# A two-layer streaming encoder: feed-forward turns interleaved, meta tokens left out of the last layer, meta merges packed into one bank

### What does this kernel compute?

```python
def hybrid_layer(x, ...):
    h = rms_norm(x, norm1_g)
    proj = h @ w_in
    q, k, v, u, gate_pre = jnp.split(proj, [512, 1024, 1536, 2048], axis=-1)
    g_pool, g_sb = jnp.split(jax.nn.sigmoid(gate_pre + b_gate), 2, axis=-1)
    a = pool_mixer(u, pool_mix, pool_scale)       # trailing means minus the token, a map per group
    s = stick_breaking_attention(q, k, v)         # 8 heads of 64, strictly causal, no softmax
    merged = g_pool * (a @ w_branch_pool) + g_sb * (s @ w_branch_sb)
    x = x + merged @ w_out
    gt, up = jnp.split(rms_norm(x, norm2_g) @ w_ffn_in, 2, axis=-1)    # 1024 -> 2 x 2816
    return x + (jax.nn.silu(gt) * up) @ w_ffn_out

# 16 meta tokens are put ahead of the 2048 tokens; two layers; a last norm; the meta tokens are dropped
hcat = jnp.concatenate([meta, x], axis=1)
for layer in range(2):
    hcat = hybrid_layer(hcat, ...)
return rms_norm(hcat, final_norm_g)[:, 16:]
```

### Which lines change?

- Feed-forward, TensorE's order: the first input pair (fc = 0) of the next turn comes before the output matmuls of this one. The sums of a norm come after the second pair of a turn, wait for each squared chunk by itself, and tile 4's sums come after the first pair of the feed-forward. ScalarE and VectorE follow the same order, and VectorE spreads the eight scaled chunks of a norm over the pairs.
- Feed-forward, meta tile: the input products of all hidden channels of a slab go to one bank, with one silu and one VectorE product; the eight output chunks go to one bank with one addition.
- Last layer: tile 0 has no queries, attention block, merge, output projection or feed-forward. Its keys, values and pool inputs remain.
- Meta merges: the two fills of an item become one, "gm", with four groups of columns in one bank, two sigmoids and one product.
- Projections of the pool inputs of the next tile stand between the bands and mixes of a tile.
- The last tile's output gets its own space, so that VectorE waits for no store.

```diff
+ORDER_LAST = [1, 2, 3, 4]
...
+        self.tiles = ORDER if l + 1 < DEPTH else ORDER_LAST
+        self.units = [(kb, hp) for kb in range(0 if 0 in self.tiles else 1, 17) for hp in range(4)]
...
+            early += [(t, ('band', i, 0)), (t, ('band', i, 1))] + following[0:1]
+            early += [(t / 2, ('mix', i, 0)), (t, ('band', i, 2)), (t / 2, ('mix', i, 1)), (t, ('band', i, 3))]
+            early += following[1:2] + [(t / 2, ('mix', i, 2))] + following[2:3] + [(t / 2, ('mix', i, 3))] + following[3:4]
...
+        late = [(0.6 if i == 0 else 1.73 if (half, i) == ('gb', 4) else 2.6, (half, n, i))
+                for tiles in ((1, 0, 2), (4, 3)) for n in range(8) for i in tiles if i in self.tiles
+                for half in (('ga', 'gb') if i > 0 else ('gm',))]
...
             def norm_sums(l, i, tag):
-                pe.wait_ge(act_done, ('sq', tag, i, 7))
-                b = next_bank()
+                b = next_bank(('sum', tag, i))
                 for kc in range(8):
+                    pe.wait_ge(act_done, ('sq', tag, i, kc))
...
+            def ffn_piece(l, j, i, fc):
...
+                b = next_bank(('fi', l, j, i))
+                for gu in range(2):
+                    for f in range(nfc):
+                        for kc in range(8):
+                            o_ = wib + kc * stride + gu * (stride // 2) + f * 128
+                            c = (gu * 4 + f) * 16
+                            ins = e.matmul(PS(b, c, c + 16), lhsT=MIX[:, o_:o_ + 128], rhs=H(kc, t0, t1),
+                                           start=kc == 0, stop=kc == 7)
+                ins.then_inc(*mm_done.event(('fi', l, j, i, 0, 1)))
+                freed_by[b] = (dve_done, ('fa', l, j, i, 0))
...
+            def ffn(l):
+                turns = [(j, i) for j in range(6) for i in PLANS[l].tiles]
+                ffn_piece(l, 0, 1, 0)
+                norm_sums(l, 4, ('n1', l))
+                for t, (j, i) in enumerate(turns):
+                    for fc in range(1, FFN_SLABS[j][1] if i > 0 else 1):
+                        ffn_piece(l, j, i, fc)
+                        if fc == 1 and j == 5 and PLANS[l].prev[i] is not None:
+                            after = [PLANS[l].prev[i]] if PLANS[l].prev[i] > 0 else [3, 0]
+                            for p in after:
+                                norm_sums(l, p, ('n2', l))
+                    if t + 1 < len(turns):
+                        ffn_piece(l, *turns[t + 1], 0)
+                    ffn_down(l, j, i, t % 2)
...
             def squares(l, i, tag, x_key):
-                act.wait_ge(dve_done, x_key)
...
                 for kc in range(8):
-                    e.activation(out=BW[:, kc * 512:kc * 512 + t1 - t0], in_=X(kc, t0, t1),
+                    act.wait_ge(dve_done, x_key + (kc if tag[0] == 'n1' or i > 0 else 7,))
+                    e.activation(out=squared(tag, i, kc), in_=X(kc, t0, t1),
                                  func=AF.Square).then_inc(*act_done.event(('sq', tag, i, kc)))
...
+            def meta_gates(l, n):
...
+                act.wait_ge(mm_done, ('bs', l, n, 0))
...
+                for h in range(2):
+                    bc = PC_BG + l * 16 + 8 * h + n
+                    ins = e.activation(out=half((n, 0), 0, kept)[:, 16 * h:16 * h + 16], in_=PS(6, 16 * h, 16 * h + 16),
+                                       func=AF.Sigmoid, bias=PRM[:, bc:bc + 1])
...
+                        if j == 5 and p is not None:
+                            after_ffn(l, p if p > 0 else 3, {1: range(3), 2: range(3, 6), 3: range(6, 8)}[fc])
+                            if p == 0 and fc == 3:
+                                after_ffn(l, 0, range(8))
+                    if t + 1 < len(turns):
+                        gated_up(l, *turns[t + 1], 0, (t + 1) % 2)
+                    down_added(l, j, i)
```

More of the change, by code:

```diff
@@ L107, in att_chunks @@
     return [(k, min(k + w, n)) for k in range(0, n, w)]
[L110 to L151, removed]
@@ L185, in build_once @@
+PLANS = [Plan(l) for l in range(DEPTH)]
+def build_once(tables, strict):
     nc = bass.Bass("TRN2", target_bir_lowering=False)
@@ L274, in wt, with half @@
             return FB[:, o:o + kbs * nq].rearrange("p (k t) -> p k t", t=nq)
-        def half(item, h):
+        def half(item, h, kept):
             n, i = item
@@ L291, in half, with merged @@
             return CST[:, 576:576 + 1024].bitcast(F32)
-        def merged(item):
-            r = KEPT.index(item) % 3
+        def merged(item, kept):
+            r = kept.index(item) % 3
             if r == 2:
@@ L302, in merged, with squared, scale_of, log_of @@
             return FB[:, o:o + 512]
+        def squared(tag, i, kc):
+            if tag[0] == 'n2' and i == 0:
+                return BW[:, 4096 + kc * 16:4112 + kc * 16]
+            return BW[:, kc * 512:kc * 512 + TT[i][1] - TT[i][0]]
+        def scale_of(tag, i):
+            if tag[0] == 'n2' and i == 0:
+                return BW[:, 5120:5152].bitcast(F32)
+            return FW[:, 512:512 + TT[i][1] - TT[i][0]]
+        def log_of(tag, i):
+            if tag[0] == 'n2' and i == 0:
+                return BW[:, 5152:5184].bitcast(F32)
+            return FW[:, 0:TT[i][1] - TT[i][0]]
+        def Y(i, kc):
+            if i < 4:
+                return BW[:, 4096 + kc % 4 * 1024:5120 + kc % 4 * 1024].bitcast(F32)
+            return Ht[:, kc * 1024:kc * 1024 + 1024].bitcast(F32)
         def MG(n, i):
@@ L362, in proj_fm @@
                 pe.wait_ge(dve_done, ('h1', l, i, 7))
-                b = next_bank(only)
+                b = next_bank((kind, l, i, m), only)
                 for kc in range(8):
@@ L375, in proj_tok @@
                 pe.wait_ge(dve_done, ('h1', l, tile_of(kb), 7))
-                b = next_bank(only)
+                b = next_bank((kind, l, kb), only)
                 for kc in range(8):
@@ L420, in att_z @@
             def att_z(l, s):
-                u, k0, k1, first, last, _ = STEPS[s]
-                kb, hp = UNITS[u]
+                u, k0, k1, first, last, _ = PLANS[l].steps[s]
+                kb, hp = PLANS[l].units[u]
                 q0, q1 = KB[kb]
@@ L509, in half_b, with meta_item @@
                 freed_by[6] = (dve_done, ('bs', l, n, i))
+            def meta_item(l, n):
+                t0, t1 = TT[0]
+                k = PLANS[l].slab[n, 0]
+                off = k % 2 * GATE_N
+                pe.wait_ge(gate_in[k % 2], (l, k))
+                pe.wait_ge(act_done, ('a', l, 0, 3))
+                pe.wait_ge(act_done, ('o', l, PLANS[l].unit[0, 3]))
+                bank(6)
+                for c, first, count in ((0, 0, 8), (16, 1024, 8), (32, 2048, 4), (48, 2560, 4)):
+                    for kc in range(count):
+                        o_ = off + first + kc * 128
+                        moving = H(kc, t0, t1) if count == 8 else mixv(A0 if c == 32 else Q0, kc, t0, t1)
+                        ins = e.matmul(PS(6, c, c + 16), lhsT=WB[:, o_:o_ + 128], rhs=moving,
+                                       start=kc == 0, stop=kc == count - 1)
+                ins.then_inc(*mm_done.event(('bs', l, n, 0)))
+                freed_by[6] = (dve_done, ('bs', l, n, 0))
@@ L511, in attention @@
             def attention(l):
+                steps, fill_bank, units = PLANS[l].steps, PLANS[l].fill_bank, len(PLANS[l].units)
                 att_z(l, 0)
                 att_z(l, 1)
-                for s in range(len(STEPS)):
-                    u, k0, k1, first, last, fills = STEPS[s]
+                for s in range(len(steps)):
+                    u, k0, k1, first, last, fills = steps[s]
                     for kind, a, b in fills:
                         if kind in ('q', 'k'):
-                            proj_fm(l, a, b, kind, only=FILL_BANK[kind, a, b])
+                            proj_fm(l, a, b, kind, only=fill_bank[kind, a, b])
@@ L525, in attention @@
                         elif kind == 'ga':
                             half_a(l, a, b)
+                        elif kind == 'gm':
+                            meta_item(l, a)
                         else:
                             half_b(l, a, b)
-                    if s == AV_STEP[u] and u >= LAG:
+                    if s == PLANS[l].av_step[u] and u >= LAG:
                         att_av(l, u - LAG)
-                    if s + 2 < len(STEPS):
+                    if s + 2 < len(steps):
@@ L615, in _ @@
                 for i in (3, 0):
-                    for m in range(4):
+                    for m in range(4 if i in PLANS[l].tiles else 0):
                         proj_fm(l, i, m, 'q')
@@ L625, in _ @@
                 last_branch(l)
-                for i in ORDER[1:]:
+                for i in PLANS[l].tiles[1:]:
                     out_proj(l, i)
[L628 to L634, removed]
+                    norm_sums(l, PLANS[l].prev[i], ('n1', l))
+                ffn(l)
             norm_sums(DEPTH - 1, 4, ('n2', DEPTH - 1))
@@ L735, in attention @@
```

(77 more changed lines are left out.)

451 lines of the change are left out of this document (239 added, 212 removed).

### What did one profiled run look like?

How to read it: one execution, slowest core, us unless ns; L and a number is a source line. 1 busy time by engine, 2 the same in 40 slices (tenths; PEclk the granted TensorE clock), 3 DMA queues, 4 the chain that set the end, 5 groups by cost and what they waited for, 6 DMA issues and landing times.

```text
span 2455.6 us, 36708 instructions; the slowest of 8 cores (2432.8 to 2455.6 us)
## 1 busy us (share of the span) xinstructions
PE 2034.9 (83%) x13015; PEld 939.0 (38%) x13224; DVE 1258.5 (51%) x1417; ACT 784.8 (32%) x1375; POOL 660.9 (27%) x443
## 2 busy tenths in 40 slices
PE   4698788892978999999697878889568899999985
PEld 1344333441434444444343333334233444444432
DVE  2255577895453433443434546779825433333343
ACT  3356544561221111111334564456403111111133
POOL 0054566685200000000004446668820000000000
PEclk9899888995989999999799998999778999999997
DMA  9044567899913023030143446779895303303011
GB/s 205 19 77 83 96 119 138 145 171 143 230 28 52 9 44 52 9 61 35 70 95 57 83 83 119 129 123 177 140 226 99 52 1 52 52 1 52 1 69 69
DMA packets 413936, 212.76 MB, mean 87 GB/s; under 512 B 332992, under 2 KB 382272, under 8 KB 413760
## 3 DMA queue, kind: packets, MB, share of 16 engines
q1 hardware_dynamic: 363344, 134.76, 26.9%
q0 software_dynamic: 50416, 75.65, 19.1%
HBM read 183.05 MB, written 23.20 MB: 84 GB/s over the span
## 4 chain that ended last, share of the span: by engine, by line
PE 73%; DMA 7%; issue 6%; DVE 5%; ACT 4%; SPq 3%; POOL 1%; DVEq 0%; ACTq 0%; POOLq 0%
PE psb L581 26%; PE psb L593 12%; PE psb L379 5%; PE psb L476 5%; PE psb L497 4%; PE psb L367 4%; PE psb L562 3%; PE psb L460 3%; DMA X<-xT 3%; PE psb L433 3%; PE psb L483 2%; SPq L1187 2%; DMA FB<-FB 2%; PE psb L506 2%; PE psb L345 2%
## 5 line engine op out<-in xcount | busy, mean ns | idle before, releaser
L922 DVE TENSOR_TENSOR_SCAN X<-X,psb 128x144 f32<-128x144 f32 (+16 forms) x272 | 620.2, 2309 | 169.8 <-ACT X L743 165.8
L581 PE MATMUL psb<-H,MIX 128*128 128x512 bf16 (+1 forms) x3432 | 651.5, 344 | 36.8 <-DVE X L974 32.6
L1073 POOL TENSOR_TENSOR X<-X 16x16 bf16<-16x16 f32 (+16 forms) x204 | 390.8, 1919 | 312.5 <-DVE X L922 228.1
L581 PEld LDWEIGHTS psb<-H,MIX 128*128 128x128 bf16 x3520 | 300.4, 99 | 381.5 <-issue 62.9
L962 DVE TENSOR_TENSOR MIX<-FB,psb 128x512 bf16<-128x512 f32 (+1 forms) x220 | 128.2, 584 | 502.1 <-PE psb L581 458.6
L593 PE MATMUL psb<-MIX 128*128 128x512 bf16 (+1 forms) x1760 | 322.6, 337 | 56.9 <-DVE MIX L962 54.1
L796 ACT ACTIVATE FB<-psb 128x512 f32<-128x512 f32 (+1 forms) x220 | 112.4, 514 | 796.8 <-PE psb L581 782.9
L974 DVE TENSOR_TENSOR X<-X,psb 128x512 f32<-128x512 f32 (+1 forms) x480 | 271.1, 583 | 109.4 <-PE psb L593 108.4
L743 ACT ACTIVATE X<-psb 128x800 f32<-128x800 f32 (+10 forms) x360 | 290.9, 827 | 73.4 <-PE psb L433 39.0
L593 PEld LDWEIGHTS psb<-MIX 128*128 128x128 bf16 x1760 | 145.0, 98 | 234.3 <-issue 78.4
L1102 POOL DMA_DIRECT2D MIX<-w_ffn_in x24 | 21.3, 890 | 752.1 <-PE psb L593 740.7
(11 more groups left out here) (98 smaller groups left out, 1474.4 us busy)
## 6 DMA issues: line engine op xcount, KB each, us to landing
WB<-w_gates POOLq DMA_DIRECT2D x32, 768.0 KB, 7.7
MIX<-w_ffn_in POOLq DMA_DIRECT2D x20, 1024.0 KB, 12.7
X<-xT SPq DMA_DIRECT2D x8, 2048.0 KB, 27.6
MIX<-w_ffn_out POOLq DMA_DIRECT2D x10, 1024.0 KB, 18.4
x_spill<-X SPq DMA_DIRECT2D x4, 2048.0 KB, 7.3
X<-x_spill SPq DMA_DIRECT2D x4, 2048.0 KB, 25.0
yT<-FB SPq DMA_DIRECT2D x32, 256.0 KB, 2.2
MIX<-merged SPq DMA_DIRECT2D x6, 1024.0 KB, 17.7
```

What stands on the lines that cost most here:

```text
L581: ins = e.matmul(PS(b[gu], 0, N), lhsT=MIX[:, o_:o_ + 128], rhs=H(kc, t0, t1), start=kc == 0, stop=kc == 7)
L922: e.tensor_tensor_scan(out=left, data0=left, data1=PS(7, 0, 1, 0, nq).to_broadcast([nq, n]), initial=1.0, op0=ALU.mult, op1=ALU.add).then_ ...
L1073: e.tensor_tensor(out=weights(u, hh, nq)[:, 0:n], in0=stick(u, nq)[:, hh, 0:n], in1=stick(u, nq)[:, hh, 1:n + 1], op=ALU.subtract).then_in ...
```

### How long did it take before?

| | us |
|---|---|
| timed runs, lowest | 2472.54 |
| timed runs, median of three | 2572.3 |
| timed runs, highest | 2726.29 |
| the profiled execution | 2457.16 |
| its span, slowest core | 2455.6 |
| TensorE matmuls busy | 2034.9 (83%) |
| VectorE busy | 1258.5 (51%) |
| ScalarE busy | 784.8 (32%) |
| GpSimd busy | 660.9 (27%) |
| chain that ended last, TensorE's share | 73% |

### Faster or slower?

Change in run time: -9.9%.

The changed kernel takes 2226.16 us (median of 9 runs, lowest 2218.51) against 2476.44 us (median of 10, lowest 2459.95). The ratio is 0.9008, 95% interval 0.8968 to 0.9048, so 9.9% less time, or about 244 us. (In some executions the cores of one die run slower; the ratio leaves them out, the medians above do not.)

A forecast was written before the change was run, and what follows sets the result against it. TensorE was taken to bound the kernel in the feed-forward, about 1,050 us of the span. Savings of 75 + 25 + 20 + 15 + 10 = 145 us from 2457 us gave 2312 us; the forecast was set at 2320 us, 2265 to 2380.

The forecast's parts named there:

- Waits of the feed-forward: Feed-forward input and output matmuls: pair ahead and packed meta columns remove about 75 of 93.7 us of TensorE idling.
- norm sums, 25 of 39.3 us: TensorE's norm sums wait 39.3 us for squares and square roots; chunk by chunk, behind a next-tile pair, 25 us saved.
- Meta merges, 15 of 46.7 us: Attention: meta gates idle TensorE 32.1 and 14.6 us; other waits remain there, so only 15 us counted as saved.
- All else in attention and the last layer's meta work there, 10 us: Last layer's meta query block, queries and output projection, plus projections placed between bands and mixes: 10 us saved.
- Meta turns left out of the last layer: Last layer's feed-forward: output matmuls start 21.9 us apart, 25.6 around a meta turn; 3.7 us per 5.5 slabs, 20 us.
- The strongest way to end slower: Feed-forward: TensorE waits every turn, clock sinks 0.98 to 0.81, 1,050 us stretches by 220, about 2530 us; slower by over 2%: 0.02.

### Why was the prediction wrong: right path in the feed-forward, attention counted at a third, slow matmuls left out?

The forecast was 2320 us (2265 to 2380), from a sum of 145 us saved. The direction and the bound were right: TensorE sets the end of the feed-forward, and taking its waits away shortened the kernel. The size was not: 2226 us, 228 us less by the spans of the two profiles. Two steps failed. Of the waits for meta gates in attention the prediction counted only a third, as TensorE would meet other waits there, and so gave attention, with the last layer's meta work in it, 15 + 10 = 25 us where the medians of the eight cores show 24.5 + 49.4 = 74 us. And it put at nothing that TensorE's matmuls ran slower behind the waits, which was some 27 us (an estimate, below).

**The main cause of the gain is the new order of the feed-forward.** With the first input pair of the next turn no longer ahead of the output matmuls, the changed kernel took 2303 us instead of 2225, 78 us more; with the norms done in a lump as well, 2341 us, 116 us more. This is nearly half of the 244 us that the ratio gives, and in the first layer it is nearly all that the feed-forward and its output projection gained (61.3 of 65.6 us, medians of the eight cores). Most of the rest is the 16 meta tokens: packing their merges in the first layer gave 24 us, leaving them out of the last layer 38 us in the new order. In the old order the omission was worth more, since there a meta turn adds its waits: in the last slab of the kernel before it took 26 us, in the changed kernel it adds 3 us. With both orders put back, the last layer's output projection and feed-forward are still 46.8 us shorter than in the kernel before, where leaving out the meta tokens is worth 21.6 us in the new order. That the 46.8 us are the omission is argued: no run keeps the meta tokens in the old order, and the last tile's own space for its output has no run of its own either.

**Waits of the feed-forward, 75 of 93.7 us, and norm sums, 25 of 39.3 us: the waits were right, the discount and what follows a wait were not.** TensorE's waits there went from 36.8 + 56.9 + 39.3 = 133 us to 16 us, so 117 us against the 100 counted. (The waits of the norm sums were not all for squares, and none for square roots: the row names squares for 15.9 us, VectorE's sums of x for 11.8 and silus for 11.3.) And the output projection and feed-forward stages lost 47 us of busy time too (1104.7 to 1057.8 us of matmuls over both layers), of which the last layer's omitted meta work is only some 16 to 18 us (2.4 us for each full slab, which is what a meta turn adds in layer 0 after the change, and about 3 us of output projection). The other 29 us or so was never in the idle column: nearly all of it is the same matmuls done slower behind a wait or a meta turn. An estimate from the timelines of the two profiles: at the 0.216 us that a matmul over 512 columns takes where nothing waits, those of these stages took about 37 us too long before and 9 us after. In the timeline of the kernel before, ten input matmuls after a wait of 6.77 us took 0.44 us each and the next 52 took 0.22 us, the levels of 1.2 and 2.4 GHz; the granted clock of the last slabs, which the prediction took for 0.98 like the rest of the feed-forward, was 0.89 before and 1.00 after. The Trainium skill, TensorE: Matmul & The Clock Gate, section "Part 1: The HAM clock gate", says that the clock sinks to 1.2 GHz when TensorE idles and gives 426.7 and 215.7 ns from start to start for 512 columns at the two levels; the 0.44 and 0.22 us of this trace agree within 4%.

**Meta merges, 15 of 46.7 us: this step failed.** The prediction took it that TensorE would for the most part only wait for transposes, scans or transfers instead. With the two fills put back in the first layer alone the kernel took 24 us more, and attention there 21.2 us more on the slowest cores (28.4 us by the medians of the eight). The waits for VectorE's product over 16 columns grew by 12.4 us there and TensorE's busy time by 13.7 us, at a granted clock of 0.89 instead of 0.91: the waits were on the path whole. This is as much as attention saved in the first layer (24.5 us). In the last layer it saved 49.4 us by the medians; 24.4 us came back when the meta tokens did, and the 25.0 us left is of the size of the packing.

**All else in attention and the last layer's meta work there, 10 us: too small.** Keeping the meta tokens in the last layer cost 22.1 us in its attention alone, 13.2 us of it matmuls. The changed order of projections, bands and mixes, which was counted in, gave nothing that could be seen.

**Meta turns left out of the last layer, 3.7 us for each of 5.5 full slabs, 20 us: nearly right.** In the new order the last layer's output projection and feed-forward took 21.6 us more with the meta tokens kept. In the old order a slab of 1 to 4 took 92.3 us with the meta turn and, with the pair ahead undone and no meta turn, 87.7 us, so 4.6 us and not 3.7. For the last slab the term was taken from the wrong turn: there the meta turn held the norm of tile 3 and took 26 us, though 19 us of this was waits that the first terms counted.

**The strongest way to end slower** was that squares, logarithm and exponential would stand ahead of the next pieces and starve TensorE. It did not happen: in slabs 1 to 4 of both layers TensorE's busy time equals the stretch (341.2 of 341.2 and 331.5 of 331.5 us), and in the last slabs, where the norms stand, it is 87.4 of 89.0 and 84.8 of 86.1 us.

By stages, in medians of the eight cores: attention 74 us where 15 us and part of 10 were counted, and all outside it 162 us (65.6 + 90.3 and 6.1 in the tail) where 75 + 25 + 20 = 120 us were counted.

### What carries over to other kernels?

Put the first product of the next tile between the last product of this one and its consumer: a wait of 1.05 us, 5% of a turn, was worth 78 us here, with its followers. A small tile is not small work: 16 columns took as many instructions, banks and hand-overs as 512, and one bank with one instruction per hand-over gave 24 us in the merges of one layer; in slabs 1 to 4 of the feed-forward the same packing gave nothing as long as no pair stood ahead (369.9 us against 369.1). When a wait is on the engine that sets the end, start from its whole length, and look at the matmuls after it too: if they are slower than their neighbours, the wait costs more than the idle column says.

### What was not expected of the hardware?

In the run with the old order of projections, TensorE on core 1 slowed with no wait at all, once in each of the last layer's slabs 1 to 4, at about the time when the next slab's weights came in. Stretches of that core, the first a full turn, the others the input matmuls of the turn after it:

```profile
1871.24:1892.11 20.87, 20.87 (x97) 9.43 (x96) 8.25 (x12) 2.39 (x4) 0.00 (x0) 0.99 0.00 1
1892.11:1896.00 3.89, 3.89 (x17) 1.63 (x15) 0.69 (x1) 0.60 (x1) 2.52 (x3) 0.81 0.24 20
1896.00:1900.00 4.00, 4.00 (x20) 1.71 (x18) 0.69 (x1) 0.60 (x1) 0.00 (x0) 0.94 1.12 159
1900.00:1907.38 7.38, 7.38 (x33) 3.26 (x32) 1.37 (x2) 1.20 (x2) 0.00 (x0) 0.92 1.24 209
```

The granted clock is 0.81 to 0.94 in a stretch that TensorE fills, and 64 matmuls took 15.27 us instead of 13.81; the lowest clock stands before most of the load. Core 5 of the same run took 13.81 us for every such group of these slabs. In the changed kernel, with the same loads, cores 0, 1, 3, 5, 6 and 7 took 13.81 us for each of them too, so the arrival of weights is not enough to slow TensorE. What is, stays open.
